# Block 2's mixer: the retention's gate, the last norm, the means and the gate sums each move one place in their engine's order

### What does this kernel compute?

```python
def hybrid_mixer(xn, w_in, b_forget, ..., subln_g, ret_gn_g, w_out, layer_idx):
    proj = xn @ w_in
    qa, ka, va, qb, kb, vb, fb, qc, kc, vc, gc = jnp.split(proj, ...)
    o = causal_block_attention(qa, ka, va, HEAD_DIM ** -0.5)
    o_a = o[:, :, 0] - lam * o[:, :, 1]
    o_a = merge_heads(rmsnorm(o_a, subln_g) * (1.0 - lam_init))
    log_f = jax.nn.log_sigmoid(fb + b_forget)
    cum = jnp.cumsum(log_f, axis=1).transpose(0, 2, 1)
    o_b = merge_heads(causal_block_attention(qb, kb, vb, FOX_DIM ** -0.5, cum))
    o_c = retention_chunkwise(rotary(qc), rotary(kc) * (RET_DIM ** -0.5), vc)
    o_c = merge_heads(head_groupnorm(o_c)) * ret_gn_g
    o_c = jax.nn.silu(gc) * o_c
    return jnp.concatenate([o_a, o_b, o_c], axis=-1) @ w_out
```

### Which lines change?

Four calls move within their engines' programs, in both layers. On ScalarE, the first half of the retention's value and gate (`put_vgc(l, 0)`, with the Silu) comes after the side tasks' step that holds the last attention product and its squares, and no more before it. On VectorE, the norm of the last differences comes ahead of the third of four masks of the retention, and no more ahead of the fourth; the retention's means come ahead of a half split, and no more behind it. On TensorE and VectorE, the forget gate's sums and their copies come one tick later. No instruction is added or taken out.

```diff
@@ tensor: fox_gate
             def fox_gate(l):
-                for _ in range(3):
+                for _ in range(4):
                     yield
                 y = LF[:, 8:16]
                 pe.wait_ge(*lf.at(l))
@@ scalar: block 2, piece vgc
                     if (kp, t) == (1, 0):
                         task = retention(l)
                         lane.side.append(task)
+                    if (kp, t) == (1, 1):
                         put_vgc(l, 0)
                 put_vgc(l, 1)
                 lane.until(("scored", l))
@@ vector: fox_gate
                 dve.tensor_tensor(y, x, z, ALU.subtract).then_inc(*lf.inc(l))
                 yield
                 yield
+                yield
                 dve.wait_ge(*fxc.at(l))
@@ vector: retention
-                    if h in (1, 3):
+                    if h in (1, 2):
                         next(diff)
                     dve.wait_ge(*rs2.at(l, h))
@@ vector: block 2, before out2
                 half(("mx", l), 0, [gc(("sub", l))] * 4)
-                for _ in range(2):
-                    lane.rest()
-                    next(task)
+                next(task)
+                lane.rest()
+                next(task)
```

### What did one profiled run look like?

How to read it: one execution, slowest core, us unless ns; L and a number is a source line. 1 busy time by engine, 2 the same in 40 slices (tenths; PEclk the granted TensorE clock), 3 DMA queues, 4 the chain that set the end, 5 groups by cost and what they waited for, 6 DMA issues and landing times.

```text
span 2427.6 us, 30660 instructions
## 1 busy us (share of the span) xinstructions
PE 2395.8 (99%) x12208; PEld 2025.8 (83%) x12208; DVE 1752.9 (72%) x2128; ACT 1492.6 (61%) x1946; POOL 85.7 (4%) x105
## 2 busy tenths in 40 slices
PE   8999999999999999999999999999999999999998
PEld 6888899888888998888888888888888888888886
DVE  5655655566457556565555579999999999999997
ACT  5344544444555445654446668787777777878775
POOL 0000010000000000010000110000000000000000
PEclk9999999999999999999999999999999999999999
DMA  8453575554545555345555369999999999999992
GB/s 289 139 174 122 176 258 190 174 174 139 164 148 193 188 183 168 123 161 181 168 186 177 122 239 387 394 393 377 385 381 382 381 383 379 383 380 376 384 386 97
DMA packets 267968, 612.10 MB, mean 252 GB/s; under 512 B 12408, under 2 KB 17382, under 8 KB 267820
## 3 DMA queue, kind: packets, MB, share of 16 engines
q1 hardware_dynamic: 263340, 594.31, 69.0%
q0 software_dynamic: 4320, 15.49, 1.6%
q10 hardware_dynamic: 160, 0.27, 0.0%
HBM read 599.26 MB, written 11.01 MB: 251 GB/s over the span
## 4 chain that ended last, share of the span: by engine, by line
PE 95%; DVE 3%; ACT 1%; POOL 0%; issue 0%; DMA 0%; SPq 0%; ACTq 0%; DVEq 0%
PE PS L748 24%; PE PS L750 24%; PE PS L749 24%; PE PS L802 3%; PE PS L798 3%; PE PS L800 2%; PE PS L740 2%; PE PS L734 2%; PE PS L735 1%; PE PS L890 1%; PE PS L1337 1%; PE PS L845 1%; DVE WL L2183 1%; PE PS L854 1%; PE PS L960 1%; PE PS L929 1%
## 5 line engine op out<-in xcount | busy, mean ns | idle before, releaser
L2183 DVE TENSOR_TENSOR WL<-raw,WH 128x1024 fp32r<-128x1024 f32 (+2 forms) x796 | 930.5, 1211 | 305.9 <-ACT WH L1615 300.2
L1615 ACT CAST WH<-raw 128x1024 fp32r<-128x1024 f32 (+2 forms) x796 | 792.5, 1042 | 328.8 <-PE PS L750 283.6
L748 PE MATMUL PS<-WH,XTH 128*128 128x512 f32 (+2 forms) x1944 | 771.0, 397 | 0.0
L750 PE MATMUL PS<-WH,XTL 128*128 128x512 f32 (+2 forms) x1944 | 754.5, 388 | 0.0
L749 PE MATMUL PS<-WL,XTH 128*128 128x512 f32 (+2 forms) x1944 | 753.0, 387 | 0.0
L750 PEld LDWEIGHTS PS<-WH,XTL 128*128 128x128 f32 x1944 | 365.2, 188 | 76.0
L748 PEld LDWEIGHTS PS<-WH,XTH 128*128 128x128 f32 x1944 | 365.8, 188 | 72.9 <-issue 2.6
L749 PEld LDWEIGHTS PS<-WL,XTH 128*128 128x128 f32 x1944 | 366.1, 188 | 69.1
L2183 DVE TENSOR_TENSOR WL<-AR,WH 128x1024 fp32r<-128x1024 f32 x334 | 391.6, 1221 | 26.7 <-ACT WH L1615 26.0
L1615 ACT CAST WH<-AR 128x1024 fp32r<-128x1024 f32 x334 | 334.2, 1052 | 65.9 <-PE PS L750 65.8
L748 PE MATMUL PS<-WH,HTH 128*128 128x512 f32 x706 | 275.3, 390 | 1.4 <-DVE HTL L2839 1.4
(11 more groups left out here) (339 smaller groups left out, 1973.3 us busy)
## 6 DMA issues: line engine op xcount, KB each, us to landing
raw<-in_w_in SPq DMA_DIRECT2D x92, 1024.0 KB, 5.2
raw<-in_moe_w_gate SPq DMA_DIRECT2D x57, 1024.0 KB, 7.6
raw<-in_moe_w_up SPq DMA_DIRECT2D x57, 1024.0 KB, 8.0
AR<-in_moe_w_down SPq DMA_DIRECT2D x57, 1024.0 KB, 8.3
AR<-in_moe_w_gate SPq DMA_DIRECT2D x55, 1024.0 KB, 8.0
AR<-in_moe_w_up SPq DMA_DIRECT2D x55, 1024.0 KB, 8.2
raw<-in_moe_w_down SPq DMA_DIRECT2D x55, 1024.0 KB, 8.4
raw<-in_w_up SPq DMA_DIRECT2D x32, 1024.0 KB, 5.6
```

Of the source, the lines that this page charges most:

```text
L748: pe.matmul(o, lh, rh, start=start, stop=False, skip_group_check=True)
L750: return pe.matmul(o, ll, rh, start=False, stop=stop, skip_group_check=True)
L1615: act.copy(WH[:, i % WR, c], slots[s][:, c]).then_inc(*wh.inc(i, h))
L2183: dve.tensor_tensor(WL[:, i % WR, c], slots[s][:, c], WH[:, i % WR, c].bitcast(F32), ALU.subtract).then_inc(*wl.inc(i, h))
```

### What were the times without the change?

| | |
|---|---|
| time, median of 3 | 2428.56 us (2428.14 to 2428.93) |
| the profiled execution | 2428.89 us, span 2427.6 us |
| granted TensorE clock | 0.999 |
| TensorE matmuls busy | 2395.8 us (99%) |
| VectorE busy | 1752.9 us (72%) |
| ScalarE busy | 1492.6 us (61%) |
| GpSimd busy | 85.7 us (4%) |
| DMA | 251 GB/s over the span |
| chain that ended last | TensorE 95%, VectorE 3%, ScalarE 1% |

### What was predicted before the run?

TensorE, busy 2395.8 of 2427.6 us, was taken as the bound, so its idle time in block 2's mixer was the possible gain. 2.0 + 1.0 + 1.0 = 4.0, less 0.2: 2428.6 - 3.8 = 2424.8 us, range 2423.0 to 2427.5.

### What happened to the run time?

The edit hardly moved the run time (-0.14%).

| | before | after |
|---|---|---|
| time, median of 20 | 2428.18 us (2427.02 to 2429.80) | 2424.53 us (2423.57 to 2427.23) |
| ratio to before | | 0.9986, 95% interval 0.9980 to 0.9992 |
| span of the profiled execution | 2427.6 us | 2423.2 us |

The change saves 3.65 us, 0.15%, where 3.8 us was forecast. First the page of the kernel after (busy us, share of the span, instructions), then the waits of TensorE over the span (us in total, times, longest).

The account below looks back on a forecast made before the run.

Parts of the forecast that it names:

- The gate sums: Layer 0: sums one step later lose TensorE's 1.0 us wait for VectorE's log-forget difference, if running sums are still copied in time.
- the norm's term: Before the mixer's transposes: all 2.0 us that TensorE waits for the last norm, over two layers, should go.
- the term for new waits: Whole change: 0.2 us taken off the 4.0 us sum for small new waits.
- the gain is what TensorE idles in these mixers: Block 2's mixer: only TensorE's idle time can be won; beating 0.2% (4.9 us) needs more idle than the waits show.
- The norm's chain: Last attention product, roots, norm: product about 1.2 us sooner plus 0.3 from the mask, 1.5 against 1.0 waited per layer.
- The means: Second half of the transposes: means ahead of a 1.21 us weight split remove the retention's wait, 0.5 us a layer, 1.0 total.
- The rival of the forecast: Both layers: delayed gate or split ends a TensorE wait, along with late running sums; 2430 us, no chance of its own given.

### Why was the prediction right, with two steps that balanced each other?

The forecast was 3.8 us saved, 2.0 from the wait for the last norm, 1.0 from the wait for the gated retention, 1.0 from the gate sums, less 0.2 for new waits. The kernel went from 2428.18 to 2424.53 us, 3.65 us less. **The main cause is the pair of moves around the last norm, ScalarE's gate behind the last attention product and VectorE's norm ahead of the third mask: with them the wait for the norm, 1.0 us in each layer, is gone. Alone they took the kernel from 2428.14 to 2425.90 us, and by TensorE's positions in the trace they had saved 2.8 us behind the second mixer. The gate sums, moved alone, saved 0.9 us in layer 0.**

That the sum came so near is in part luck. By TensorE's positions it was made up of 0.9 us from the gate sums, 2.7 from the norm's wait and what stood ahead of it, 1.0 from the gated retention's wait, and 1.0 lost to a new wait: the norm's term was 0.7 too small, the term for new waits 0.8 too small, and the two errors cancel.

**That the gain is what TensorE idles in these mixers: right; that the list of its waits holds all of it: wrong, by 0.39 us a layer (below).** TensorE is busy 99% of the span and waits for no weights here, and what was taken out in the mixers reached the end: TensorE was 3.63 us ahead behind the second mixer, and the medians differ by 3.65.

**The norm's chain: right in its length, wrong in how its parts add.** The forecast took 1.2 us from the gate's place and 0.3 us from the norm's, against a wait of 1.0 us a layer. Both figures came out: set against TensorE's third scores, the last attention product came 1.2 us sooner (1047.32 - 1044.87 = 2.45 us ahead of them before, 1045.97 - 1042.33 = 3.64 after), and the norm 1.5 us (1.49 us behind them before, 0.04 after). But they do not add, since the norm starts at the later of two events, the roots' arrival and the end of what VectorE has in front of it. The table has, with all other parts of the change in place, how much sooner than in the kernel before TensorE came to the transposes of the gated retention in layer 1, counted from a common point at 942 us:

| | norm ahead of the 4th mask | norm ahead of the 3rd mask |
|---|---|---|
| gate ahead of the product | 1.8 us | 1.96 us |
| gate behind the product | 1.94 us | 3.63 us |

(The 1.8 us is an estimate, the sum of the sums alone, 1.03, and the means alone, 0.79.) With the gate moved and the norm not, TensorE waited 1.3 us a layer for the norm, longer than the 1.0 before the change, because the norm stood behind a mask that itself waits for TensorE's scores. With the norm moved and the gate not, the roots came late. Either alone is worth 0.1 to 0.2 us, no more than such leads wander by themselves (up to 0.25); both together 1.8.

**The norm's term was mis-sized, twice.** It was put at 2.0 us. It was 1.37 us a layer at the first transposes of the mixer's result: beside the listed wait of 0.98 there were 0.39 us ahead of it, most of it in the retention's scores, where the fourth head's started 0.34 us behind the third head's (0.01 after the change), 0.05 us after the late second mask had stopped reading their bank; the list does not show it. And 0.5 us a layer came back as a new wait right behind: TensorE's retention products wait for the fourth mask. Both late masks need scores that TensorE makes just ahead of the transposes, so while TensorE stood waiting for the norm it had also been waiting for these masks, unseen. The forecast had 0.2 us for all new waits; this one took 1.0. A wait of 0.2 us for an eviction of the qkb bank also came, right behind the gate sums; it lies ahead of the point where their gain was read (0.94 us in the changed kernel), so it is already taken off.

**The means: the wait went, and not for the reason given.** The forecast was that 1.0 us goes since the means come ahead of a split of 1.2 us. In the kernel before that is true: with this move alone the wait went and 0.5 us a layer was saved by TensorE's positions (2427.66 us). In the changed kernel it does nothing: with the means back behind the split the kernel took 2424.39 us against 2424.53, the wait stayed away, and the means started 0.03 us later against the transposes. The gated retention was ready 12.85 us after the first transposes before (1061.71 + 0.69 - 1049.55) and 12.84 us after (1058.98 + 0.69 - 1046.83). What changed is TensorE, which began the second half of the transposes 12.32 us behind the first instead of 11.82, by the 0.5 us it had lost at the products; the last four of them, which read the gated retention, follow 0.6 us behind that start, and so just find it ready. So the 0.5 us was counted once as a wait that goes and should have been counted once more as a wait that comes; one move paid for the other.

**The gate sums: right.** 1.0 us forecast, 0.93 measured by TensorE's positions with that part alone (2426.95 us), in layer 0 only, with the copies done 1.6 us ahead of the transposes that read them. The rival of the forecast, late sums and a delayed gate or split that cost TensorE time, about 2430 us, did not come: both halves of the values and the gate were there at 1047.64 (1047.16 + 0.48), ahead of the products that need the values at 1048.18.

**What the table load cost.** In the changed kernel ScalarE's scaling of the values ended at 1045.13, the load took 1.28 us, and the Silu began at 1046.43: the switch took 1.30 us in all. The Trainium skill, page "ScalarE: Activation LUTs", section "What ACT_TABLE_LOAD costs", states about 1283 ns for the load and about 1380 ns more for a drain. The load agrees with this trace to 0.01 us; the drain is not seen in it, and the measurement decides.

**How far a list of waits leads.** TensorE's list named three gaps rightly. The norm's closed once the norm came sooner, the gate sums' once the sums stood later in its program, and the gated retention's though that came no sooner, as TensorE came later. The Trainium skill, page "Perfetto Trace Analysis", section "Optimization Strategy", gives that procedure: find the gaps on the engine concerned, find what each waits on, and then "determine how to make those dependencies start sooner, or complete faster". The trace agrees for the norm's gap; what it adds is that this gap had hidden 0.5 us of a second, and that the list left out 0.39 us in front of it.

### What carries over to other kernels?

Where an instruction waits both for data and for its turn in an engine's program, moving one alone may gain nothing: here gate and norm were each worth at most 0.2 us and together 1.8. Before a listed wait is booked as a gain, look at what the waiting engine needs next and when that is ready; what became ready during the wait turns into a wait of its own, here 0.5 of 1.37 us. For parts of a microsecond in a kernel of milliseconds, compare the start of the same instruction in two traces from a common point on, as the medians of 10 to 20 runs could not tell these parts apart.

### What did the runs show that was not expected?

A score that waits for a bank can be missing from the list of waits: the 0.39 us around the retention's last scores stand in no row of TensorE's waits, and show only as a score that stands apart from its group. And the eight traces, whose code is the same up to 942 us, had TensorE at one place of its program between 940.66 and 942.11 us, a spread of 1.5 us, as much as the parts that were to be measured. Nearly all of it was there at 22 us (what came between 22 and 942 us was 0.07 us at most), so a common point anywhere behind that takes it out. It comes from TensorE's first products, which start 0.43 us apart at first and 0.23 us apart later; that step came at about 15 us in the trace of the kernel with the gate put back, and at about 18 us in that of the kernel before. The granted clock reads 1.00 in both there, and what sets the moment is not shown. The same two instructions in the kernel before, and then with the gate put back:

```profile
16.23 0.63 PE L735 MATMUL PS<-WL,XTH 128*128 128x512 f32 x1
...
18.49 0.49 PE L748 MATMUL PS<-WH,XTH 128*128 128x512 f32 x1
```

```profile
15.68 0.39 PE L735 MATMUL PS<-WL,XTH 128*128 128x512 f32 x1
...
17.17 0.48 PE L748 MATMUL PS<-WH,XTH 128*128 128x512 f32 x1
```

Both had begun these products at 12.2 us, and 1.32 us lie between them at the second row. In the trace of the kernel with gate and norm alone, one wait near the end, 2.53 us where the other traces have 1.40, cost as much as one of the parts.
